# Eight filling parts dealt over three steps, and the output weights' rounding moved to a step's end

## The diff under test

The last pair's parts are dealt 3, 3, 2 to steps 24 to 26 instead of 4, 4 to steps 24 and 25. GLA's pieces are turned in steps 29 to 32 instead of 28 to 31. The output weights' blocks are rounded in steps 27 to 32 (one each) and two in step 33, instead of one in each of steps 26 to 33, and on ScalarE behind the step's exponents instead of ahead of its copies.

```diff
@@ pieces_at, FILLERS @@
-        return (2 * (a - 28), 2 * (a - 28) + 1) if 28 <= a < 28 + len(B_PIECES) // 2 else (None, None)
+        return (2 * (a - 29), 2 * (a - 29) + 1) if 29 <= a < 29 + len(B_PIECES) // 2 else (None, None)
+
+    def out_weights_at(a):
+
+        return range(a - 27, a - 26) if 27 <= a < 33 else range(6, KD) if a == 33 else range(0)
...
-    for a, count in enumerate([4, 4, 2, 2, 2, 2, 0, 0] * 3 + [4, 4]):
+    for a, count in enumerate([4, 4, 2, 2, 2, 2, 0, 0] * 3 + [3, 3, 2]):
@@ GpSimd, end of a step @@
-            if 26 <= a < 34:
-                low(C_WOE + a - 26)
+            for k in out_weights_at(a):
+                low(C_WOE + k)
@@ ScalarE: ahead of copy_turned, now behind exponent @@
-            if 26 <= a < 34:
-                high(C_WOE + a - 26)
             groups = blocks_of[a - 1] if 1 <= a <= NW else []
...
             if a < NW:
                 for e in range(2):
                     exponent(a, e)
-
+            for k in out_weights_at(a):
+                high(C_WOE + k)
@@ VectorE @@
             if a < NW:
                 masked(a, 0)
-                if pieces_at(a)[0] is not None:
-                    gate_b(pieces_at(a)[0])
+            if pieces_at(a)[0] is not None:
+                gate_b(pieces_at(a)[0])
+            if a < NW:
                 masked(a, 1)
```

## The program it belongs to

```python
a_out = a_out.reshape(b, s, A_WIDTH) * jax.nn.silu(ag)
...
g_out = head_rmsnorm(g_out).reshape(b, s, B_VAL_WIDTH).astype(x.dtype) * jax.nn.silu(bg)
mix = jnp.concatenate([a_out, g_out], axis=-1) @ even_w_out[e]
...
x = x + rmsnorm(mix, post_norm[layer])
```

## The kernel as it stood

| what | value |
|---|---|
| time, median of three | 987.95 us |
| time of the profiled execution | 987.98 us |
| span of the profile | 986.2 us |
| TensorE busy | 946.3 us (96%) |
| VectorE, ScalarE, GpSimd busy | 639.0, 529.8, 344.6 us |
| start of steps 24, 25, 26, 27, 28 on TensorE | 519.87, 529.93, 536.82, 541.01, 545.61 us |
| start of steps 29, 30, 31, 32 on TensorE | 553.72, 559.54, 565.75, 572.37 us |
| start of the output projection | 578.12 us |
| distance of two projection products in a row | 0.23 us |

### Its profile

The page is one execution under the profiler, slowest core; times in us unless marked ns, Lnnn a source line. Parts: engine busy times, 40 slices in busy tenths (PEclk is TensorE's granted clock), DMA queues, the critical chain, the costliest instruction groups (busy, mean ns, idle before and its releaser), DMA issues.

```text
span 986.2 us, 15056 instructions
## 1 busy us (share of the span) xinstructions
PE 946.3 (96%) x5642; PEld 781.3 (79%) x5642; DVE 639.0 (65%) x1102; ACT 529.8 (54%) x908; POOL 344.6 (35%) x437
## 2 busy tenths in 40 slices
PE   7999999999998999998999899999999999999997
PEld 5888899978786777776777678888888888888885
DVE  5359899697798935445464636673668492989152
ACT  6657688776664345544455653343364453785211
POOL 0021364476777524243322662201322221226100
PEclk9999999999999999998999999999999999999999
DMA  9515311011332342123112553221311121113062
GB/s 352 162 44 80 68 48 43 2 43 33 97 97 70 91 129 88 33 69 125 34 40 79 183 178 119 85 107 58 93 43 43 46 61 43 43 44 128 1 213 85
DMA packets 70014, 83.88 MB, mean 85 GB/s; under 512 B 3448, under 2 KB 52664, under 8 KB 69944
## 3 DMA queue, kind: packets, MB, share of 16 engines
q1 hardware_dynamic: 68528, 81.33, 25.6%
q10 hardware_dynamic: 1416, 1.63, 1.5%
HBM read 64.07 MB, written 18.35 MB: 84 GB/s over the span
## 4 chain that ended last, share of the span: by engine, by line
PE 54%; DVE 5%; ACT 3%; DMA 2%; issue 2%; POOL 2%; SPq 0%; POOLq 0%; DVEq 0%; ACTq 0%
PE ps L1771 16%; PE ps L1773 15%; PE ps L1772 15%; PE ps L2028 2%; PE ps L2044 2%; DMA g_two<-gla_d 1%; DVE prob L1530 1%; PE ps L1883 1%; ACT pT L1121 1%; DMA raw_row<-in_even_w_out 1%; DMA gla_d<-g_two 1%; PE ps L2112 1%; PE ps L1884 1%; PE ps L1885 1%; DVE tmp L1640 1%
## 5 line engine op out<-in xcount | busy, mean ns | idle before, releaser
L1771 PE MATMUL ps<-hH,wH 128*128 128x512 f32 (+1 forms) x356 | 139.8, 393 | 2.9 <-POOL wL L684 1.9
L1773 PE MATMUL ps<-hH,wL 128*128 128x512 f32 (+1 forms) x356 | 136.3, 383 | 0.0
L1772 PE MATMUL ps<-hL,wH 128*128 128x512 f32 (+1 forms) x356 | 135.9, 382 | 0.0
L1771 PE MATMUL ps<-h1H,w_slot_H 128*128 128x512 f32 x256 | 99.8, 390 | 0.0
L1773 PE MATMUL ps<-h1H,w_slot_L 128*128 128x512 f32 x256 | 99.6, 389 | 0.0
L1772 PE MATMUL ps<-h1L,w_slot_H 128*128 128x512 f32 x256 | 99.6, 389 | 0.0
L1375 DVE TENSOR_SCALAR_CACHE_REDUCE junk<-score,cand 128x768 bf16<-128x768 f32 (+3 forms) x128 | 96.7, 810 | 1.1
L684 POOL TENSOR_TENSOR wL<-raw,wH 128x1024 fp32r<-128x1024 f32 x28 | 69.3, 2481 | 56.7 <-ACT wH L876 56.2
L681 POOL TENSOR_TENSOR w_slot_L<-raw,w_slot_H 128x1024 fp32r<-128x1024 f32 x16 | 41.4, 2584 | 125.6 <-ACT w_slot_H L872 125.6
L1771 PEld LDWEIGHTS ps<-hH,wH 128*128 128x128 f32 x356 | 67.5, 190 | 16.9 <-POOL wL L684 2.7
L1773 PEld LDWEIGHTS ps<-hH,wL 128*128 128x128 f32 x356 | 67.3, 189 | 13.4
(11 more groups left out here) (289 smaller groups left out, 2346.9 us busy)
## 6 DMA issues: line engine op xcount, KB each, us to landing
raw<-in_even_w_in SPq DMA_DIRECT2D x28, 512.0 KB, 4.2
raw<-in_odd_w_in SPq DMA_DIRECT2D x16, 512.0 KB, 4.0
xt<-in_x_cols SPq DMA_DIRECT2D x8, 512.0 KB, 8.7
xn<-in_x SPq DMA_DIRECT2D x8, 512.0 KB, 10.0
gate_d<-gst SPq DMA_DIRECT2D x16, 256.0 KB, 2.1
raw_row<-in_even_w_out SPq DMA_DIRECT2D x8, 512.0 KB, 3.4
xt<-in_x SPq DMA_DIRECT2D x8, 512.0 KB, 3.5
x_d<-xt SPq DMA_DIRECT2D x8, 512.0 KB, 2.6
```

Of the source, the lines that this page charges most:

```text
L1771: pe.matmul(dst, lH, rH, start=k == 0, stop=False)
L1772: pe.matmul(dst, lH, rL, start=False, stop=False)
L1773: return pe.matmul(dst, lL, rH, start=False, stop=k == nk - 1)
```

## A guess before measuring

TensorE bounds steps 24 and 25, a ring of ScalarE, TensorE, VectorE and GpSimd steps 26 to 32, then TensorE again. A standstill of 4 us less 0.5 makes it about 3.5 us slower: 991.5 us, range 986.8 to 994.5.

## On the chip

Change in run time: +0.66%.

The changed kernel takes 991.43 us (median of 7 runs, 990.04 to 993.38). The kernel before, in 7 runs beside them, takes 985.53 us (982.45 to 988.31). The ratio is 1.0066 with a 95% interval of 1.005 to 1.0082: 5.9 us slower. The profiled execution of the changed kernel has a span of 989.4 us, 3.2 us more than the one before (986.2 us), but that one came 2.1 us later to step 24 (519.87 against 517.80 us), where no code differs yet.

A forecast was written before the change was run, and what follows sets the result against it.

The forecast's parts named there:

- Step 24 loses one filling part (1.4 us): Step 24: one filling part of six products, 1.4 us, leaves it; about 0.3 us of gain expected before step 28.
- a wait of about 1.5 us for the bank's scaling: Step 25: two projections share a bank, so TensorE waits about 1.5 us for VectorE's mask and scaling.
- Step 28's wait for the weights' load goes: Step 28: ScalarE's 2.19 us wait for output weights, and TensorE's 2.45 us with it, are removed.
- a `low` ahead of the near mask comes: At a step's end, `high` puts `low` (2.38 us) ahead of GpSimd's near mask (0.67) of the next step.
- A ring from exponent through `high`, `low`, near mask and mask back to the exponent: Ring steps: 6.5 to 7 us each, eating what step 28 gives back; last exponent about 0.5 us earlier.
- The ring as summed up: Exponent 1.15, `high` 1.06, `low` 2.38, near mask 0.67, mask and maximum 1.22, about 0.5 us handing over.
- The projection starts right behind the last weighing: Output projection: starts at 578.12 us and wants block 7 after seven groups of 0.69 us, at 583.
- block 7's `low` ends 13.5 us after the last exponent's end: Tail: block 7 loads until 583.5 us; its `high` and `low` end near 587.
- TensorE stands 4 us before it: Output projection: 4 us of standstill for block 7, less the 0.5 us by which the last exponent comes earlier.
- 3.5 us slower in all: Whole kernel: about 3.5 us slower, as all behind the standstill is bound by TensorE; slower given 0.65.

## Afterwards

### Why the forecast time came true and some of its steps did not

**The main cause.** The loss is the end of the first layer. From step 31's first logits to the first turning behind the output projection (the tail) the kernel before takes 34.3 us and the changed one 38.7: 4.4 of the 5.3 us by which the two traces differ from step 24 on; by the times the loss is 5.9 us. Two latenesses stand there side by side. The turning and gating of the last two GLA pieces moved into step 32, ahead of the first tile's split on VectorE, so that the projection starts 15.9 instead of 12.4 us behind the last logits. TensorE stands 2.15 us of this for the split, and about 1 us is the turning itself, which step 31 held before. And block 7 of the output weights is ready only 5.6 us after that start, for which TensorE stands another 0.56 us. With the rounding put back where it was, and only the dealing and the later turning left, the tail took 39.2 us, 3.25 us of it by the later start and about 1.6 us by a lower clock; with the dealing alone, 34.3. Between those two kernels, on the same chip, the later turning cost 4.55 us by the times. Moving the split ahead of the gating alone left TensorE standing 2.40 us for block 7 and gained nothing; rounding a step earlier alone gained 0.9 us; both together 2.3 us by the trace, where TensorE then stood for neither. By the times, however, the kernel with both repairs is 0.63% above the kernel before and the changed one 0.66%: that the tail is late is shown, that repairing it wins the time back is not.

**The steps of the prediction, one by one.**

- *Step 24 loses one filling part (1.4 us), step 25 gets a wait of about 1.5 us for the bank's scaling, some 0.3 us gained before step 28.* Step 24 fell from 10.06 to 8.70 us, the wait was 1.46 us, and steps 24 to 27 together gained 0.8 us. With the parts dealt 4, 4 again and the rest of the change kept, the kernel stayed 0.83% above the kernel before, so this wait is not what the changed kernel loses by.
- *Step 28's wait for the weights' load goes, a `low` ahead of the near mask comes.* Both happened: the load's wait of 2.19 us is gone, and VectorE's second mask waits 2.67 us for GpSimd in its place. So step 28 gave no waiting back: TensorE stood 2.64 us of it instead of 2.45. It became 2.1 us shorter because two pieces fewer were turned in it and its granted clock was 0.96 instead of 0.80.
- *A ring from exponent through `high`, `low`, near mask and mask back to the exponent, 6.5 to 7 us a step, brings the last exponent about 0.5 us earlier.* This step failed. Counted from step 24's start, the last exponent begins at 571.40 - 517.80 = 53.6 us instead of 572.32 - 519.87 = 52.45: 1.15 us later. Steps 29 and 30 took 8.18 and 7.62 us. The ring as summed up left out three things that the trace shows: the load of the attention's gate, which stands behind a load of weights in SyncE's order and made VectorE wait 1.01 us in step 30; VectorE's copy, which took 2.20 instead of 0.23 us in that step while GpSimd's `low` ran; and TensorE's clock, 0.61 granted over step 29 after 2.02 us of standing. TensorE stood no longer in step 29 than before the change (0.38 against 0.41 us), so what that step grew by, 2.4 us, is the clock. The kernel that only has the split moved has the same program until step 32; there the mean granted clock of step 29 was 0.76, and the step took 7.21 us.
- *The projection starts right behind the last weighing; block 7's `low` ends 13.5 us after the last exponent's end, and TensorE stands 4 us before it.* The block's time was met: 586.02 - 572.55 = 13.5 us. The start and the standstill were not, and this is the other step that failed: the projection began 3.5 us later behind the last logits than reckoned, after the split, for which TensorE stood 2.15 us, and so it stood only 0.56 us for block 7. The tail's 4 us were near the measured 4.4 partly by luck, as the larger of its two causes was missing from the prediction.
- *3.5 us slower in all.* The measured difference is 5.9 us. That the forecast time of 991.5 us was met so closely is luck: the kernel before took 985.53 us in its seven runs, and not the 987.95 us from which the sum started.

On VectorE's long copy, the Trainium skill, page "SBUF — State Buffer", section "Who interferes with whom", says that a copy on VectorE can take a second pair of SBUF ports which it shares with GpSimd, and that whoever comes second is blocked until the other's whole instruction is done; it names a VectorE instruction with two inputs in SBUF beside a GpSimd instruction that reads SBUF as another such case. The trace agrees: the copy began at 559.18 us, 0.24 us after a `low` of 2.35 us, and ended at 561.38, 0.09 us after it. The split's subtraction, with both inputs in SBUF, agrees too: it took 3.26 us from 577.14 and ended 1.08 us after block 5's `low` had (579.32); in the kernel before it took 3.27 us beside a `low` as well, but there it was over as the last weighing ended, and held nothing up.

**What stays open.** By the times, the kernel before with only the parts dealt 3, 3, 2 is 0.3 to 0.7% slower and the changed kernel with both tail repairs 0.4 to 0.8%, 4.3 and 6.1 us by the medians; by the traces they lose 0.7 and 2.3 us from step 24 on. All three traces of the kernel before are of executions with spans of 984.8 us and more, while others of it were as short as 979.9 us, so the traces probably show too little loss for every kernel here. The short executions go with a higher mean granted clock (nine at 0.997 took 981.1 us or less, while the changed kernel's seven had 0.991 to 0.993), so drops of the clock are a likely part of it; whether they also escape the load's wait in step 28 was not seen. The comparison of the tail rests on differences between traces and does not hang on this, as far as the tail of the kernel before is 34.3 us in all three of them; the size of the whole loss, and how much of it the tail makes up by the times, does.

### What to carry to other kernels

Work that is moved a step later to fill an idle step has to be followed to the end of the stage: here the last two pieces and the last two blocks landed behind the last step, where nothing hides them, and the tail grew by 4.4 us. Where one late thing hides another, repairing the first alone only uncovers the second (with the split early, TensorE stood 2.40 us for block 7), so they have to be repaired together before either is judged. And loads that are issued in order turn one late release into late data for others: with the pieces turned in steps 28 to 31 again, VectorE stood 5.58 us for a gate whose load was issued behind waiting loads of weights. Loads that the path needs soon should not stand behind loads that wait.

### What the runs showed of the hardware that was not expected

TensorE's granted clock fell to its lower level (0.61 as a mean over step 29; the levels are 1.2 and 2.4 GHz) after a step in which the engine was busy for 3.37 of 6.01 us and its longest pause was 2.02 us. Products that start 0.17 us apart in the kernel before's step 29 started 0.32 us apart. How long it stays low can differ between executions with the same work ahead of it: step 29 took 8.18 us at 0.61 in one kernel and 7.21 us at 0.76 in another whose program is the same up to there. Nor does the same pause always cost the clock: after TensorE had stood 2.14 to 2.16 us for the split, the projection's first two tiles ran at 1.00 in the changed kernel and in the one that only rounds the weights a step earlier, and at 0.93 with the rounding back in its old place and with the parts dealt 4, 4 again.
